# Query and key of the forgetting attention computed with tokens on the partitions, then turned on TensorE

**Profile.** The page is one execution under the profiler, slowest core; times in us unless marked ns, Lnnn a source line. Parts: engine busy times, 40 slices in busy tenths (PEclk is TensorE's granted clock), DMA queues, the critical chain, the costliest instruction groups (busy, mean ns, idle before and its releaser), DMA issues.

```text
span 1968.9 us, 33900 instructions
## 1 busy us (share of the span) xinstructions
PE 1937.0 (98%) x14983; PEld 1801.7 (92%) x14983; DVE 1421.0 (72%) x1645; ACT 1044.8 (53%) x1250; POOL 100.4 (5%) x114
## 2 busy tenths in 40 slices
PE   7999999999999998999999999999999999999999
PEld 6999889999999995999999998799999999889998
DVE  7776678876787555877587658887758765778763
ACT  6554556554555344654465455575436544566542
POOL 3000001000200001100100000010000000001000
PEclk9999999999999998999999999999999999999999
DMA  7655434656665683665666553356566655435653
GB/s 233 196 189 186 150 129 150 193 188 195 195 193 182 204 244 89 193 193 182 203 192 194 181 184 129 108 173 194 185 203 188 195 190 183 140 128 173 193 190 110
DMA packets 336384, 350.45 MB, mean 178 GB/s; under 512 B 10077, under 2 KB 331886, under 8 KB 336238
## 3 DMA queue, kind: packets, MB, share of 16 engines
q1 hardware_dynamic: 331742, 343.58, 55.0%
q10 hardware_dynamic: 4496, 4.70, 1.1%
HBM read 346.04 MB, written 2.22 MB: 177 GB/s over the span
## 4 chain that ended last, share of the span: by engine, by line
PE 92%; DVE 3%; ACT 2%; DMA 2%; issue 1%; POOL 1%; ACTq 0%; SPq 0%; DVEq 0%; POOLq 0%
PE banks L1465 28%; PE banks L1449 21%; PE banks L1444 21%; PE banks L1435 5%; PE banks L1437 4%; PE banks L1436 4%; PE banks L1479 3%; DMA u_away<-sb_u_pad 1%; PE banks L1698 1%; PE banks L1751 1%; ACT sb_w_high L471 1%; PE banks L1718 1%; DVE sb_w_low L809 1%; PE banks L1735 1%; PE banks L1939 1%
## 5 line engine op out<-in xcount | busy, mean ns | idle before, releaser
L809 DVE TENSOR_TENSOR sb_w_low<-sb_raw,sb_w_high 128x2048 fp32r<-128x2048 f32 (+1 forms) x332 | 751.5, 2266 | 210.9 <-ACT sb_w_high L471 210.2
L471 ACT ACTIVATE sb_w_high<-sb_raw 128x2048 fp32r<-128x2048 f32 (+1 forms) x332 | 618.8, 1869 | 126.7 <-DMA sb_raw<-in_ffn_w_down 107.9
L1465 PEld LDWEIGHTS banks<-sb_x_both,sb_w_high 128*128 128x128 f32 x3162 | 406.2, 188 | 27.5
L1465 PE MATMUL banks<-sb_x_both,sb_w_high 128*128 128x256 f32 x3162 | 410.8, 276 | 0.0
L1444 PE MATMUL banks<-sb_x_both,sb_w_high 128*128 128x512 f32 x1235 | 357.8, 394 | 2.4 <-ACT sb_w_high L471 2.4
L1449 PE MATMUL banks<-sb_x_both,sb_w_low 128*128 128x256 f32 x2472 | 351.9, 277 | 0.0
L1449 PEld LDWEIGHTS banks<-sb_x_both,sb_w_low 128*128 128x128 f32 x2472 | 321.6, 188 | 8.9
L1465 PEld LDWEIGHTS banks<-sb_h_both,sb_w_high 128*128 128x128 f32 x1656 | 216.4, 188 | 16.5
L1465 PE MATMUL banks<-sb_h_both,sb_w_high 128*128 128x256 f32 x1656 | 219.1, 276 | 0.0
L1444 PEld LDWEIGHTS banks<-sb_x_both,sb_w_high 128*128 128x128 f32 x1235 | 201.7, 188 | 17.4 <-ACT sb_w_high L471 2.6
L1449 PE MATMUL banks<-sb_h_both,sb_w_low 128*128 128x256 f32 x1216 | 169.2, 276 | 0.0
(11 more groups left out here) (237 smaller groups left out, 2443.2 us busy)
## 6 DMA issues: line engine op xcount, KB each, us to landing
sb_raw<-in_ffn_w_gate SPq DMA_DIRECT2D x88, 1024.0 KB, 5.3
sb_raw<-in_ffn_w_up SPq DMA_DIRECT2D x88, 1024.0 KB, 5.3
sb_raw<-in_ffn_w_down SPq DMA_DIRECT2D x64, 1024.0 KB, 5.1
sb_raw<-in_ffn_w_down SPq DMA_DIRECT2D x32, 768.0 KB, 4.5
sb_raw<-in_fox_w_in SPq DMA_DIRECT2D x24, 1024.0 KB, 5.3
sb_raw<-in_conv_w_pw SPq DMA_DIRECT2D x12, 1024.0 KB, 5.6
sb_raw<-in_diff_w_in SPq DMA_DIRECT2D x12, 1024.0 KB, 5.1
sb_raw<-in_fox_w_out SPq DMA_DIRECT2D x8, 1024.0 KB, 4.9
```

Of the source, the lines that this page charges most:

```text
L471: act.activation(slot(w_high, b)[:, 0:width(b)], slot(raw, b)[:, 0:width(b)], ACT.Copy).then_inc(S["high_ready"], 1)
L809: dve.tensor_tensor(slot(w_low, b)[:, 0:width(b)], slot(raw, b)[:, 0:width(b)], slot(w_high, b)[:, 0:width(b)].bitcast(F32), ALU.subtract) ...
L1465: return pe.matmul(bank[at][:, half * SEQ:(half + 1) * SEQ], high[:, n * P:(n + 1) * P], m_part, start=first, stop=last, skip_group_check= ...
```

**Timings so far.**

- time, median of 2 runs: 1971.22 us (1970.8 to 1971.65)
- profiled execution: 1970.69 us, span 1968.9 us
- PE busy: 1937.0 us, 98%, x14983
- DVE busy: 1421.0 us, 72%
- ACT busy: 1044.8 us, 53%
- chain that ended last: PE 92%, DVE 3%, ACT 2%, DMA 2%
- granted TensorE clock: 0.997 of full
- DMA: 177 GB/s from HBM over the span

**Task.**

```python
def _fox_mixer(h, w_in, b_f, q_gain, k_gain, w_out):
    proj = h @ w_in                                   # 1024 -> 3072 + 16
    q = proj[..., :D_MODEL].reshape(bsz, seq, FOX_HEADS, HEAD_DIM)      # 16 heads of 64
    k = proj[..., D_MODEL:2 * D_MODEL].reshape(bsz, seq, FOX_HEADS, HEAD_DIM)
    v = proj[..., 2 * D_MODEL:3 * D_MODEL].reshape(bsz, seq, FOX_HEADS, HEAD_DIM)
    q = _rms_norm(q, q_gain)                          # over the 64 of each head
    k = _rms_norm(k, k_gain)
    cum = jnp.cumsum(log_sigmoid(proj[..., 3 * D_MODEL:] + b_f), axis=1).transpose(0, 2, 1)
    ...
        s = jnp.einsum('bqhd,bkhd->bhqk', q[:, q0:q1], k[:, :q1]) * scale
        s = s + cum[:, :, q0:q1, None] - cum[:, :, None, :q1]
        p = jax.nn.softmax(jnp.where(causal, s, -jnp.inf), axis=-1)
        outs.append(jnp.einsum('bhqk,bkhd->bqhd', p, v[:, :q1]))
    ...
    return o @ w_out
```

**Modification.** In the fox phases q and k are computed like v, with x as the stationary operand and the weights moving, so tokens lie on the partitions. ScalarE squares them from PSUM, VectorE adds up each head's 64 squares with a reduction into 8 numbers per partition, ScalarE takes the inverse root of those 8, VectorE multiplies q or k by it, and TensorE turns the result with four transposes into bank 3, from which ScalarE copies it with the gain into qT or kT. q is turned behind k's block, k is turned in v's block before its last two tiles. `head_sums` and `square`, `raw_part`, `normed` and `inverse` stay for the other attention alone.

```diff
 # ScalarE, fox_group(j), j > 0
                     split_high(b + 3 * j + 2)
+                        token_squares("q", j)
                         exps(0, g, u)
                         exps(1, g, u)
+                        token_inverse("q", j)
                     split_high(b + 3 * j + 3)
                         copy_probs(0, g, u)
                         copy_probs(1, g, u)
+                        token_squares("k", j)
                         exps(2, g, u)
-                    square("k", j, u)
-                    inverse("q", j, u)
+                        copy_turned("q", j)
                         exps(3, g, u)
                         split_high(b + 3 * j + 4)
+                        token_inverse("k", j)
+                        copy_turned("k", j)
                         copy_probs(2, g, u)
                         copy_probs(3, g, u)
-                    inverse("k", j, u)
                         o_part(g, u)
 # VectorE, fox_group(j), j > 0
                     split_low(b + 3 * j + 2)
-                    raw_part("q", j, u)
                         mask_and_max(0, g, u)
                         mask_and_max(1, g, u)
+                        token_sums("q", j)
                         normalise(0, g, u)
                         normalise(1, g, u)
+                        token_normed("q", j)
                         split_low(b + 3 * j + 3)
                         mask_and_max(2, g, u)
-                        raw_part("k", j, u)
                         mask_and_max(3, g, u)
-                    normed("q", j, u)
+                        token_sums("k", j)
                         normalise(2, g, u)
                         normalise(3, g, u)
                         split_low(b + 3 * j + 4)
-                    normed("k", j, u)
+                        token_normed("k", j)
                     values(j, u)
 # VectorE, the two new functions' work
+                    dve.tensor_reduce(sums[:, 0:8], by_heads(squares[:, :]), AX.X, ALU.add
+                                      ).then_inc(S[x + "_sum_done"], 1)
...
+                    dve.tensor_tensor(pair(inv[:, 24:32]), pair(inv[:, 16:24]),
+                                      inv_rms[:, SEQ:SEQ + 2].unsqueeze(2).broadcast_to([P, 2, 4]), ALU.mult
+                                      ).then_inc(S[x + "_factor_ready"], 1)
...
+                    dve.tensor_tensor(by_heads(dst[:, :]), by_heads(src[:, :]),
+                                      inv[:, 24:32].unsqueeze(2).broadcast_to([P, 8, HEAD]), ALU.mult
+                                      ).then_inc(S[x + "_normed"], 1)
 # ScalarE
+                    act.activation(buf[:, 8:16], buf[:, 0:8], ACT.Ln, scale=1.0 / HEAD, bias=eps[:, :]
+                                   ).then_inc(S[x + "_log_ready"], 1)
...
+                    act.activation(buf[:, 16:24], buf[:, 8:16], ACT.Exp, scale=-0.5).then_inc(S[x + "_inv_ready"], 1)
...
+                    act.activation(dst[:, :], bank[3][:, :], ACT.Copy, scale=vec[:, gain:gain + 1]
+                                   ).then_inc(S[x + "_ready"], 1)
 # TensorE
+                def turned(x, j):
+                    c = 4 * a + j
+                    pe.wait_ge(S[x + "_normed"], c + 1)
+                    if x == "k":
+                        pe.wait_ge(S["q_ready"], c + 1)
+                    elif c:
+                        pe.wait_ge(S["k_ready"], c)
+                    src = {"q": q_raw, "k": k_raw}[x]
+                    for r in range(2):
+                        for tt in range(2):
+                            ins = pe.transpose(bank[3][:, r * SEQ + tt * P:r * SEQ + tt * P + P],
+                                               src[:, 256 * tt + r * P:256 * tt + r * P + P], ident[:, :])
+                    ins.then_inc(S[x + "_turned"], 1)
 # TensorE, fox_group(j)
-                        columns_half(bank[0], q_blk, 0)
-                        columns_half(bank[0], q_blk, 1).then_inc(S["block_done"], 1)
+                        tokens_half(bank[0], q_blk, 0)
+                        tokens_half(bank[0], q_blk, 1).then_inc(S["block_done"], 1)
...
                         turn(0, g, u)
                         turn(1, g, u)
-                    head_sums("q", j, u)
+                    turned("q", j)
                     wait_block(v_blk)
...
-                    tokens_half(bank[2], v_blk, 1, range(2))
-                    if j:
-                        head_sums("k", j, u)
-                    tokens_half(bank[2], v_blk, 1, range(2, 6))
+                    tokens_half(bank[2], v_blk, 1, range(6))
+                    turned("k", j)
                     if j:
                         turn(2, g, u)
                         turn(3, g, u)
                     tokens_half(bank[2], v_blk, 1, range(6, KT)).then_inc(S["block_done"], 1)
```

More of the change, by code:

```diff
@@ L201, in build_trunk @@
             "q_raw_ready k_raw_ready q_sq_ready k_sq_ready q_log_ready k_log_ready q_inv_ready k_inv_ready "
-            "q_sum_done k_sum_done q_normed k_normed q_swapped k_swapped q_cos q_sin k_cos k_sin "
+            "q_sum_done k_sum_done q_factor_ready k_factor_ready q_turned k_turned q_normed k_normed q_swapped k_swapped q_cos q_sin k_cos k_sin "
             "q_ready k_ready v_ready v_half_ready scores_done score_added masked exp_ready exp_half "
@@ L576, in attention, with token_squares, token_inverse, copy_turned @@
                 w = i // 9
+                def token_squares(x, j):
+                    src, dst = {"q": (bank[0], q_square), "k": (bank[1], k_square)}[x]
+                    act.wait_ge(S["block_done"], b + 3 * j + (1 if x == "q" else 2))
+                    if not j:
+                        act.wait_ge(S["inv_rms_ready"], i + 1)
+                    for tt in range(2):
+                        half = slice(256 * tt, 256 * tt + 256)
+                        ins = act.activation(dst[:, half], src[:, half], ACT.Square,
+                                             scale=inv_rms[:, SEQ + tt:SEQ + tt + 1])
+                    ins.then_inc(S[x + "_sq_ready"], 1)
+                def token_inverse(x, j):
+                    buf = {"q": q_inv, "k": k_inv}[x]
+                    c = 4 * a + j + 1
+                    act.wait_ge(S[x + "_sum_done"], c)
+                    act.activation(buf[:, 8:16], buf[:, 0:8], ACT.Ln, scale=1.0 / HEAD, bias=eps[:, :]
+                                   ).then_inc(S[x + "_log_ready"], 1)
+                    act.wait_ge(S[x + "_log_ready"], c)
+                    act.activation(buf[:, 16:24], buf[:, 8:16], ACT.Exp, scale=-0.5).then_inc(S[x + "_inv_ready"], 1)
+                def copy_turned(x, j):
+                    dst, gain = {"q": (qT, HEAD_COL + w), "k": (kT, HEAD_COL + 2 + w)}[x]
+                    act.wait_ge(S[x + "_turned"], GROUPS * w + j + 1)
+                    if j:
+                        act.wait_ge(S["scores_done"], 16 * a + 4 * j)
+                    act.activation(dst[:, :], bank[3][:, :], ACT.Copy, scale=vec[:, gain:gain + 1]
+                                   ).then_inc(S[x + "_ready"], 1)
                 def inverse(x, g, u):
@@ L590, in square @@
                     src, dst = {"q": (q_raw, q_square), "k": (k_raw, k_square)}[x]
-                    act.wait_ge(S[x + "_raw_ready"], 4 * a + g + u + 1)
+                    act.wait_ge(S[x + "_raw_ready"], g + u + 1)
                     act.activation(dst[:, :], src[:, :], ACT.Square).then_inc(S[x + "_sq_ready"], 1)
@@ L639, in fox_group @@
                     split_high(b + 3 * j + 2)
-                    if not j:
-                        softplus()
-                    square("q", j, u)
                     if j:
+                        token_squares("q", j)
                         exps(0, g, u)
                         exps(1, g, u)
-                    split_high(b + 3 * j + 3)
-                    if j:
+                        token_inverse("q", j)
+                        split_high(b + 3 * j + 3)
                         copy_probs(0, g, u)
                         copy_probs(1, g, u)
+                        token_squares("k", j)
                         exps(2, g, u)
-                    square("k", j, u)
-                    inverse("q", j, u)
-                    if j:
+                        copy_turned("q", j)
                         exps(3, g, u)
-                    if j:
                         split_high(b + 3 * j + 4)
+                        token_inverse("k", j)
+                        copy_turned("k", j)
                         copy_probs(2, g, u)
                         copy_probs(3, g, u)
-                    inverse("k", j, u)
-                    if j:
                         o_part(g, u)
                     else:
+                        token_squares("q", j)
+                        softplus()
+                        token_inverse("q", j)
+                        split_high(b + 3)
+                        token_squares("k", j)
+                        copy_turned("q", j)
```

(98 more changed lines are left out.)

**Effect.** The kernel now needs 1.4% more time.

The changed kernel takes 1999.93 us (median of 2 runs, 1998.27 to 2001.59) against 1971.22 us before. The ratio is 1.0145, 95% interval 1.0128 to 1.0161: slower by 1.45%, or 28.6 us. The profiled execution took 2001.59 us, its span is 1999.8 us.

What follows compares the result with a forecast made beforehand. TensorE, busy 98% of the span, was taken to bound the fox phases. Losses of 3 us in groups 1 to 3 and 1.3 us in group 0, over two phases, sum to 20.6 us: 1991 us, range 1981 to 2001.

Steps and rivals of the forecast that it cites:

- The size of the wait: At k's turn in groups 1 to 3, TensorE reaches it at about 244.5, k is normalised near 248.5: 4 us.
- ScalarE's shorter steps: ScalarE's split ahead of k's step starts 1.3 us earlier, without wide square, logarithm and exponential, with a copy for them.
- What is removed: Two head sums a group, 0.87 us each, give way to two sets of four transposes: 7 us saved over eight groups.
- Group 0: There the k chain lies behind the split of the cumulated gates: a loss of 1.3 us in each of two phases.
- q costs nothing: q's chain ends some 0.7 us ahead of its turn on TensorE, so it adds no cost.
- TensorE stands for 4 us: In groups 1 to 3, after this wait come 0.43 us of transposes and the old 8.25 us: 3 us lost each.
- The way to the other side: Strongest way to not slower: VectorE and ScalarE have k's factor ready when TensorE comes; the 7 us stay, 1964 us.

**Why the prediction was right in direction and cause, and missed the clock.**

The main cause of the 28.6 us (ratio 1.0145) is the place of k's normalisation. In groups 1 to 3 it stands behind a weight split on ScalarE (1.90 us) and on VectorE (2.29 us), for a block that TensorE needs more than 10 us later, while TensorE stands in front of k's turn (the four transposes of k); in group 0 it stands behind the split of the cumulated gates. The trace after shows 26.6 us of these waits in eight groups, 22.9 of them in groups 1 to 3. With nothing but the order of k's steps moved ahead of those splits, and in group 0 ahead of the gates' split, the kernel took 1965.64 us against 1970.58 us of the kernel before beside it, and the waits were 2.9 us.

- **The size of the wait: right.** The forecast was 4 us in each of groups 1 to 3; the trace has 3.82 or 3.83 us in all six. It held because every engine runs its program in order: the split's two lengths, the factor and one pass of 512 elements could be laid end to end from the timeline before.
- **ScalarE's shorter steps: right.** The forecast let ScalarE's split start 1.3 us earlier relative to TensorE. Between the two pairs of exponentials in front of that split stood a square, a logarithm and an exponential of 512 elements, 1.76 us from 242.05 to 243.81 in the trace before; after, one copy stands there, 0.57 us from 243.38 to 243.95, so 1.2 us went. The logarithm and the exponential of the inverse root, now over 8 elements and in other places, took 0.29 and 0.21 us instead of 0.67 and 0.63. The Trainium skill, page "ScalarE: Activation LUTs", section "What ACT_TABLE_LOAD costs", gives for an activation with a per-partition bias about 280 ns plus 0.83 ns an element, an estimate of 287 ns for 8 elements by that page; this trace agrees, with 290 ns on average for k's in layer 0.
- **What is removed: right.** Forecast 7 us for two head sums a group, 0.87 us each, against two sets of four transposes. With k's order moved the kernel is 4.1 us faster by the ratio (0.9979) and still waits 2.9 us, so 7.0 us are saved, give or take the 2 us of that ratio's interval.
- **Group 0: nearly right.** The forecast was a loss of 1.3 us in each phase; the wait there was 1.79 and 1.87 us, less about 0.9 us saved, 0.9 to 1.0 us.
- **q costs nothing: right.** No wait of TensorE for q's turn is listed after; in group 1 the normalised q was ready at 237.94 and its turn began at 238.37.
- **The step that failed: "TensorE stands for 4 us", then 8.25 us for the rest of the group as before.** That took the clock for granted. In the last 1.6 us of each of the six waits of 3.8 us or up to 1.1 us behind it, and behind the wait of 1.87 us of the two in group 0, the granted clock fell to 1.2 GHz for 3.4 us, twice for 6.8 us, and the transposes and the v block's last matmuls ran at it. With needless matmuls in the waits the clock stayed at 2.4 GHz and the kernel took 1990.33 us (1.0093 of the kernel before, against 1.0145), so the low clock cost 10 us; by what the waits less the saving leave of the loss, 28.6 - (26.6 - 7.0), it is 9.0, and by the spans of the two profiled executions, 1999.8 and 1988.8, it is 11.0. The forecast of 1991 us is about what the kernel takes without this. That the measured 1999.93 still lies within the range of 1981 to 2001 owes something to luck: one of its two runs, 2001.59, lies outside. The Trainium skill, page "TensorE: Matmul & The Clock Gate", section "Part 1: The HAM clock gate", names two states of a clock gate for TensorE's array, 1.2 GHz after idling and 2.4 GHz after sustained work; the windows of this case agree, with 0.50 and 1.00 as the lowest and highest granted clock in them.
- **The way to the other side** (ScalarE and VectorE so far ahead that k's factor is there, 1964 us) did not happen in the change: in the program of both engines a split stands ahead of k's step, and ScalarE's split itself began only when the exponentials of the scores were done. It is nearly what the reordered kernel does at 1965.64 us.

VectorE's half of the cause was also tried alone. With VectorE's normalisation moved ahead of its split, but ScalarE's inverse root left behind its own, the waits of groups 1 to 3 fell to 2.05 us each, 16.0 us in all eight groups, and the kernel took 1984.9 us, ratio 1.0078. Both engines' orders matter, since k's chain goes VectorE, ScalarE, VectorE.

What stays open: why of six equal waits of 2.05 us in that kernel two kept the full clock and four did not, why of the two waits in group 0 of the changed kernel only the one of 1.87 us was followed by a low one, and why two of the low stretches lasted twice as long as the others. Turning k at a later point of TensorE's program was not tried.

**What to carry to other kernels.**

When a step moves off the busiest engine into a chain over two others, ask for each link what stands ahead of it in that engine's program, and whether that is needed sooner. Here work that TensorE needed only later, for the most part two splits for a block needed more than 10 us later, cost some five times what the new form saved (26.6 us of waits and 9 of clock, against 7.0), and a few swapped lines turned 28.6 us lost into 4.1 us won. Price a new wait of TensorE with the time behind it as well: seven of the eight waits brought a lower clock, and its 9 to 11 us make about 1.3 to 1.6 us for each of them on top of the wait.

**What was not expected of the hardware.**

- With each of the six waits of 3.8 us the granted clock of TensorE fell to 0.50 of full speed, in four of them while TensorE still stood (up to 1.6 us before the wait's end) and in two behind it; at this clock six transposes took 1.14 us instead of 0.65. Of the two waits of group 0, the one of 1.79 us was followed by a full clock and the one of 1.87 us, in layer 3, by 0.74 and 0.83 in the next windows of 4 us.
- Waits of the same length need not end alike: 2.05 us was followed by windows of 4 us at 1.00, 0.57 and 0.57 within one phase. A wait that leaves the clock alone in one place is no promise for the next.
- Needless matmuls can shorten a kernel: 222 of them in waits that existed anyway gave back 10 us.
